# Two-mixer decoder on one core: the last down product by halves of the tokens, its squares and sums on VectorE, the sample outputs stored as 64 short rows

## The chip, the core and the metric

The kernel runs on one core of one Trainium2 chip. Its engines are TensorE (matmuls; "PE" in the profile, and "PEld" for its weight loads), VectorE (DVE), ScalarE (ACT), GpSimd (POOL) and SyncE (SP, which here only issues DMAs). The metric is device time in microseconds. Before the change it is 1491.82 us, the median of 3 runs (1491.81 to 1492.68).

## The reference, cut to what matters

Two layers of a decoder are computed for one prompt of 512 tokens and for 8 decode samples of one token each, everything in float32. Each layer is a mixer (attention and pooling in the first, gated delta rule in the second) and a SwiGLU feed-forward part. At the end comes the norm that this change is about:

```python
xp = xp + _swiglu(_rmsnorm(xp, norm_ffn[layer]), w_ffn_gate[layer], w_ffn_up[layer], w_ffn_down[layer])
xs = xs + _swiglu(_rmsnorm(xs, norm_ffn[layer]), w_ffn_gate[layer], w_ffn_up[layer], w_ffn_down[layer])
...
y_prompt = _rmsnorm(xp, norm_final)      # (1, 512, 1024)
y_sample = _rmsnorm(xs, norm_final)      # (8, 1, 1024)
```

An rmsnorm divides each token's 1024 features by the root of the mean of their squares and multiplies by a weight for each feature.

## The kernel before

All 520 tokens (512 of the prompt, then 8 samples) lie side by side as columns: the stream `xT` has 8 tiles of 128 features by 520 tokens. A product makes one such tile: for each 128-row block of the weight it multiplies in three parts (`w_hi` by `g_hi`, `w_hi` by `g_lo`, `w_lo` by `g_hi`, a float32 split in two), and every 128x128 weight block meets the tokens in two halves of `TH` = 260 columns, which go to two neighbouring banks of the PSUM tensor `acc`. Products are numbered through the whole kernel; the last is `N_ALL - 1`, on slot 1 (banks 2 and 3 of `acc`). The down products of the last feed-forward part sum over 6 blocks, so each is 6 x 2 x 3 = 36 matmuls (line 738), each with a weight load of its own.

Ahead of each product SP loads its weight tile (line 553), ScalarE rounds it to `w_hi` (line 1477) and VectorE makes `w_lo` (line 1888). `product` waits for `w_hi` at its start and for `w_lo` only ahead of its third part. VectorE then adds the finished tile to the stream (line 1900, `add_to_stream`). For the final norm (`norm_tile` with k = 4) ScalarE squares the tile into `sq` (line 1490) and writes `y_fin`, the tile times the norm's weight (line 1492); GpSimd adds the squares to `ssum` (line 2558, `add_squares`).

After the last product come, in this order on each engine:

- TensorE waits for the eighth `y_fin` and turns the outputs back to tokens by features, by 8 transposes for each block of 128 tokens (line 1466): blocks 0, 1 and 2, then the sums of squares of each token by 5 float32 matmuls of `ssum` against a column of ones (line 1460), then block 3 (once VectorE has read block 0 out of the banks) and the block of the 8 samples.
- ScalarE loads the table with the logarithm (line 1867), waits for the sums, makes the factor of each token in `r_tok` by `Ln` and `Exp` (lines 1872 and 1875, apart for prompt and samples), and scales blocks 1 and 3 (line 1879).
- VectorE scales blocks 0, 2 and the samples (line 2540).
- SP stores block after block as soon as each is scaled: four stores of 512 KB with rows of 4096 bytes (line 710) and one of 8 rows of 4096 bytes for the samples (line 712). Then it waits for all stores, and the kernel ends.

Of the kernel before, what the change touches and what calls it, by code (L numbers as in the profile page):

```python
# [14 lines left out]
F32 = mybir.dt.float32  # L15
F32R = mybir.dt.float32r
ALU = mybir.AluOpType
# [3 lines left out]
P = 128  # L21
# [155 lines left out]
def build(nc, a, o):  # L177

    ctx = ExitStack()
    with ctx:  # L180
# [142 lines left out]
        with ExitStack() as s:  # L323
            y_fin = sb("y_fin", [KD, T], F32, s)
            y_tok = sb("y_tok", [QB + 1, D_MODEL], F32, s)
            r_tok = sb("r_tok", 2 * (QB + 1), F32, s)

# [163 lines left out]
        for g in range(4):  # L491
# [41 lines left out]
            "pe": ["y0", "y1", "y2", "sums", "y3", "y4"], "act": ["ln", "ln_s", "rstd", "rstd_s", "y_tok1", "y_tok3"],  # L533
            "dve": ["y_tok0", "y_tok2", "y_tok4"]}.items()}
# [13 lines left out]
        def _(sp):  # L548
# [157 lines left out]
            for b in range(QB + 1):  # L706
                copier = fin["act" if b in (1, 3) else "dve"]
                sp.wait_ge(copier.sem, copier.at(f"y_tok{b}"))
                if b < QB:
                    sp.dma_start(o["y_prompt"][0, b * P:(b + 1) * P, :], y_tok[:, b]).then_inc(y_stored, 16)  # L710
                else:
                    sp.dma_start(o["y_sample"].rearrange("b t d -> (b t) d"), y_tok[0:NS, b]).then_inc(y_stored, 16)

            sp.wait_ge(y_stored, 16 * (QB + 1))
# [10 lines left out]
        def _(pe):  # L725
# [27 lines left out]
            def ffn(k, base, g_base):  # L753
                product(base, 0, KD, h_hi, h_lo, **normed(k))
                norm_sum(k)
                product(base + 1, 1, KD, h_hi, h_lo)
                for part, kt in enumerate(PARTS):
                    with pe.Fori(0 if part else 1, kt) as i:
                        product(base + 2 * i, 0, KD, h_hi, h_lo)
                        product(base + 2 * i + 1, 1, KD, h_hi, h_lo)  # L760
                    base += 2 * kt
                    with pe.Fori(0, KD // 2) as i:
                        product(base + 2 * i, 0, kt, g_hi, g_lo, lambda j: (g_hi_made, g_base + j + 1), lambda j: (g_lo_made, g_base + j + 1))
                        product(base + 2 * i + 1, 1, kt, g_hi, g_lo)
                    base += KD
                    g_base += kt
# [683 lines left out]
            banks = [acc[:, 0:2], acc[:, 2:4], aux[:, 0:2], acc[:, 0:2], acc[:, 2:4]]  # L1450
            pe.wait_ge(y_fin_made, KD)
            pe.wait_ge(acc_read, N_ALL)
            pe.wait_ge(rstd_made, 4)
            for b in range(QB + 1):
                rows_b = P if b < QB else NS
                if b == 3:
                    pe.wait_ge(ss_added, KD * 5)
                    for c in range(QB + 1):
                        rows_c = P if c < QB else NS
                        mm = nc.tensor.matmul(aux[0:rows_c, 2, 2 * c:2 * c + 2], ssum[:, c * P:c * P + rows_c], ones[:, 0:2], start=True, stop=True)  # L1460
                    Z.done("sums", mm)
                    pe.wait_ge(fd.sem, fd.at("y_tok0"))
                if b == 4:
                    pe.wait_ge(fa.sem, fa.at("y_tok1"))
                for m in range(KD):
                    tr = nc.tensor.transpose(banks[b][0:rows_b, m // 4, (m % 4) * P:(m % 4 + 1) * P], y_fin[:, m, b * P:b * P + rows_b], ident)
                Z.done(f"y{b}", tr)
# [3 lines left out]
        def _(act):  # L1471
# [10 lines left out]
            def norm_tile(k, m, slot, x_sem, x_at):  # L1482

                if k or not isinstance(m, int) or m >= 2:
# [5 lines left out]
                nc.scalar.activation(sq[:, slot], xT[:, m], ACT.Square).then_inc(sq_made, 1)  # L1490
                if k == 4:
                    nc.scalar.activation(y_fin[:, m], xT[:, m], ACT.Copy, scale=gamma(k, m)).then_inc(y_fin_made, 1)
# [374 lines left out]
            nc.scalar.preload_act_table_set("natural_log_exp_and_others")  # L1867
            act.wait_ge(zp.sem, zp.at("sums"))
            for name, fn, src_t, kw in (("ln", ACT.Ln, aux[:, 2], dict(bias=eps_col, scale=1.0 / D_MODEL)), ("rstd", ACT.Exp, r_tok, dict(scale=-0.5))):
                if name == "rstd":  # L1870
                    act.wait_ge(Z.sem, Z.at("ln_s"))
                Z.done(name, nc.scalar.activation(r_tok[:, 0:2 * QB], src_t[:, 0:2 * QB], fn, **kw))
                if name == "ln":
                    kw = dict(bias=eps_col[0:NS], scale=1.0 / D_MODEL)
                Z.done(name + "_s", nc.scalar.activation(r_tok[0:NS, 2 * QB:2 * QB + 2], src_t[0:NS, 2 * QB:2 * QB + 2], fn, **kw))
            act.wait_ge(Z.sem, Z.at("rstd_s"))
            for b in (1, 3):
                act.wait_ge(zp.sem, zp.at(f"y{b}"))
                Z.done(f"y_tok{b}", nc.scalar.activation(y_tok[:, b], (acc[:, 2:4] if b == 1 else acc[:, 0:2]).rearrange("p a t -> p (a t)"),
                                                         ACT.Copy, scale=r_tok[:, 2 * b:2 * b + 1]))  # L1880
# [3 lines left out]
        def _(dve):  # L1884
# [13 lines left out]
            def add_to_stream(n, m, slot):  # L1898
                dve.wait_ge(acc_full, n + 1)
                nc.vector.tensor_tensor(halves(xT[:, m]), accv(slot), halves(xT[:, m]), ALU.add).then_inc(acc_read, 1)  # L1900

# [634 lines left out]
            dve.wait_ge(za.sem, za.at("rstd_s"))  # L2536
            for b, bank in ((0, acc[:, 0:2]), (2, aux[:, 0:2]), (4, acc[:, 2:4])):
                rows_b = P if b < QB else NS
                dve.wait_ge(zp.sem, zp.at(f"y{b}"))
                Z.done(f"y_tok{b}", nc.vector.tensor_scalar(y_tok[0:rows_b, b], bank[0:rows_b].rearrange("p a t -> p (a t)"),  # L2540
                                                            r_tok[0:rows_b, 2 * b:2 * b + 1], None, ALU.mult))
# [3 lines left out]
        def _(pool):  # L2545
            def add_squares(k):
# [5 lines left out]
                def add(i):  # L2552
                    for s in range(2):
                        before = KD * k + 2 * i + s
                        pool.wait_ge(sq_made, before + 1)
                        if k or s or not isinstance(i, int):
# [4 lines left out]
                with pool.Fori(1, KD // 2) as i:  # L2561
                    add(i)

# [152 lines left out]
```

## Time and profile before

| what | us |
|---|---|
| time, median of 3 runs | 1491.82 |
| span of the profiled execution | 1490.2 |
| what lies around the span (time less span) | 1.6 |
| PE busy in the span | 1433.7 (96%) |
| DVE busy | 809.9 (54%) |
| ACT busy | 576.5 (39%) |
| POOL busy | 194.1 (13%) |
| end of the last product to the end of the span | 15.4 |

The median of the runs and the span come from different executions; the time of the profiled execution is taken as its span and the 1.6 us that the runs have around it. All times within the profile are counted from the start of the span. The share of the whole span says that TensorE is busy nearly always; the change touches only the last 20 us, so the rows below are nearly all from there.

### The profile page before, as it was taken

What the parts mean: (1) busy time and instruction counts of PE and PEld (TensorE: products, weight loads), DVE (VectorE), ACT (ScalarE), POOL (GpSimd) and SP (SyncE); (2) the same over time, 40 slices, a digit from 0 to 9 for tenths busy, and PEclk for the clock granted to TensorE, in tenths of its full rate; (3) what the DMA queues carried; (4) which work ended last, traced back from release to release, by engine and by line L of the source; (5) the groups of instructions that cost most, each with busy time, mean ns of one, the idle gap of its engine ahead of it and who ended that gap; (6) DMA issues with size and microseconds to landing.
All of it is one profiled execution on the core that took longest, in us unless ns stands there. A gap on an engine that the chain in (4) does not pass through costs nothing.

```text
span 1490.2 us, 29605 instructions
## 1 busy us (share of the span) xinstructions
PE 1433.7 (96%) x11476; PEld 1387.1 (93%) x11476; DVE 809.9 (54%) x1323; ACT 576.5 (39%) x1001; POOL 194.1 (13%) x192
## 2 busy tenths in 40 slices
PE   6999999999999999998999999999999999999997
PEld 5997889999999999997998888899999999999997
DVE  5576545444344334576777877766644434443443
ACT  4213224322122222446676666665442212222234
POOL 4600002200000000112322222230210000000002
PEclk8999999999999999999999999999999999999999
DMA  5563224653455333222122221233332323232322
GB/s 178 131 157 86 54 69 127 207 187 109 151 173 171 97 86 93 74 72 57 36 70 74 70 62 48 55 88 85 103 98 84 99 86 97 85 99 85 88 78 90
DMA packets 241366, 147.52 MB, mean 99 GB/s; under 512 B 5884, under 2 KB 238865, under 8 KB 240868
## 3 DMA queue, kind: packets, MB, share of 16 engines
q1 hardware_dynamic: 239376, 140.61, 32.7%
q0 software_dynamic: 1584, 5.70, 1.2%
q8 instruction: 45, 0.74, 0.2%
q10 hardware_dynamic: 332, 0.24, 0.1%
q14 instruction: 29, 0.24, 0.0%
HBM read 137.35 MB, written 26.36 MB: 110 GB/s over the span
## 4 chain that ended last, share of the span: by engine, by line
PE 85%; DVE 8%; issue 3%; ACT 2%; DMA 1%; SPq 0%; DVEq 0%; ACTq 0%
PE acc L738 58%; PE acc L1056 9%; DVE y L2254 2%; PE acc L870 1%; PE aux L919 1%; PE aux L1173 1%; PE aux L1201 1%; PE aux L947 1%; PE aux L1210 1%; PE aux L1178 1%; DVE w_lo L1888 1%; DVE h_lo L1895 1%; PE acc L983 1%; PE acc L984 1%; PE aux L1203 1%
## 5 line engine op out<-in xcount | busy, mean ns | idle before, releaser
L1888 DVE TENSOR_TENSOR w_lo<-w_raw,w_hi 128x1024 fp32r<-128x1024 f32 x200 | 261.8, 1309 | 124.7 <-ACT w_hi L1477 118.2
L1477 ACT ACTIVATE w_hi<-w_raw 128x1024 fp32r<-128x1024 f32 x200 | 209.8, 1049 | 211.9 <-PE acc L738 186.9
L738 PE MATMUL acc<-h_hi,w_hi 128*128 128x260 f32 x1600 | 211.6, 284 | 4.9 <-ACT h_hi L1489 4.0
L738 PE MATMUL acc<-h_lo,w_hi 128*128 128x260 f32 x1600 | 210.3, 284 | 0.7 <-DVE h_lo L1895 0.7
L738 PE MATMUL acc<-h_hi,w_lo 128*128 128x260 f32 x1600 | 208.5, 283 | 0.0
L738 PEld LDWEIGHTS acc<-h_hi,w_hi 128*128 128x128 f32 x1600 | 199.6, 189 | 6.8 <-ACT h_hi L1489 5.2
L738 PEld LDWEIGHTS acc<-h_lo,w_hi 128*128 128x128 f32 x1600 | 200.1, 190 | 1.5 <-DVE h_lo L1895 1.5
L738 PEld LDWEIGHTS acc<-h_hi,w_lo 128*128 128x128 f32 x1600 | 199.2, 189 | 0.0
L2558 POOL TENSOR_TENSOR ssum<-ssum,sq 128x520 f32<-128x520 f32 x40 | 56.2, 1405 | 823.7 <-issue 708.2
L738 PE MATMUL acc<-g_hi,w_hi 128*128 128x260 f32 x896 | 119.3, 284 | 7.7 <-ACT g_hi L1516 5.0
L738 PEld LDWEIGHTS acc<-g_hi,w_hi 128*128 128x128 f32 x896 | 111.6, 188 | 10.3 <-ACT g_hi L1516 6.3
L738 PE MATMUL acc<-g_hi,w_lo 128*128 128x260 f32 x896 | 116.9, 282 | 0.0
L738 PE MATMUL acc<-g_lo,w_hi 128*128 128x260 f32 x896 | 116.9, 282 | 0.0
L1516 ACT ACTIVATE g_hi<-gu 128x520 f32 (+1 forms) x44 | 28.1, 639 | 218.0 <-DVE gu L1920 218.0
L1900 DVE TENSOR_TENSOR xT<-acc,xT 128x520 f32 (+1 forms) x64 | 44.6, 697 | 123.4 <-PE acc L738 122.0
L738 PEld LDWEIGHTS acc<-g_hi,w_lo 128*128 128x128 f32 x896 | 111.4, 188 | 0.0
L738 PEld LDWEIGHTS acc<-g_lo,w_hi 128*128 128x128 f32 x896 | 111.3, 188 | 0.0
L1512 ACT ACTIVATE gate_s<-gate_n 128x520 f32<-128x520 f32 x44 | 28.2, 642 | 145.5 <-DVE gate_n L1905 145.5
L1905 DVE TENSOR_TENSOR up_n<-acc,rstd 128x520 f32<-128x520 f32 x44 | 30.8, 699 | 91.2 <-PE acc L738 91.2
L1056 PE MATMUL acc<-h_hi,w_hi 128*128 128x260 f32 x512 | 78.7, 300 | 0.1
L1056 PE MATMUL acc<-h_lo,w_hi 128*128 128x260 f32 x512 | 78.6, 298 | 0.0
L1056 PE MATMUL acc<-h_hi,w_lo 128*128 128x260 f32 x512 | 74.9, 291 | 0.0
(421 smaller groups left out, 1982.3 us busy)
## 6 DMA issues: line engine op xcount, KB each, us to landing
w_raw<-in_w_ffn_gate SPq DMA_DIRECT2D x44, 512.0 KB, 3.8
w_raw<-in_w_ffn_up SPq DMA_DIRECT2D x44, 512.0 KB, 3.8
w_raw<-in_w_ffn_down SPq DMA_DIRECT2D x32, 512.0 KB, 3.8
w_raw<-in_w_in_c SPq DMA_DIRECT2D x32, 512.0 KB, 4.1
w_raw<-in_w_in_a SPq DMA_DIRECT2D x16, 512.0 KB, 5.9
w_raw<-in_w_ffn_down SPq DMA_DIRECT2D x16, 384.0 KB, 3.4
w_raw<-in_w_out_a SPq DMA_DIRECT2D x8, 512.0 KB, 4.3
s_in<-in_state_gdn SPq DMA_DIRECT2D x8, 512.0 KB, 4.3
```

The lines of the kernel that those rows point to most:

```text
L738: last = nc.tensor.matmul(acc[:, 2 * slot + b, 0:TH], w[:, slot, k * P:(k + 1) * P], x[:, k, b * TH:(b + 1) * TH], start=part == 0 and k == 0,
L870: last = nc.tensor.matmul(acc[:, b, 0:TH], w[:, n % 2, k * P:(k + 1) * P], x[:, k, b * TH:(b + 1) * TH], start=j % 6 == 0 and k == 0, stop ...
L919: A.done(f"scores{h}{b}", nc.tensor.matmul(aux[:, b % 2, 0:(b + 1) * P], zT[rows_h, h // 2, b * P:(b + 1) * P], zT[rows_h, 4 + h // 2, 0:( ...
L1056: last = nc.tensor.matmul(acc[:, 2 * slot + b, 0:TH], w[:, slot, k * P:(k + 1) * P], x[:, k, b * TH:(b + 1) * TH], start=j == 0 and k == 0 ...
L1477: nc.scalar.activation(w_hi[:, slot], w_raw[:, slot], ACT.Copy).then_inc(w_hi_made, 1)
L1512: nc.scalar.activation(gate_s[:], gate_n[:], ACT.Silu).then_inc(silu_made, 1)
L1516: nc.scalar.activation(g_hi[:, i], gu[:], ACT.Copy).then_inc(g_hi_made, 1)
L1888: nc.vector.tensor_tensor(w_lo[:, slot], w_raw[:, slot], w_hi[:, slot].bitcast(F32), ALU.subtract).then_inc(w_lo_made, 1)
L1900: nc.vector.tensor_tensor(halves(xT[:, m]), accv(slot), halves(xT[:, m]), ALU.add).then_inc(acc_read, 1)
L1905: nc.vector.tensor_tensor(halves(out), accv(slot), halves(rstd), ALU.mult).then_inc(acc_read, 1)
L2254: stage.done(f"tap_{name}{i}", nc.vector.scalar_tensor_tensor(y[:, r, 0:SEQ], zc[:, zslot, i:i + SEQ], column(wconv[:, i], r * GH + h), y[ ...
L2558: nc.gpsimd.tensor_tensor(ssum[:], ssum[:], sq[:, s], ALU.add).then_inc(ss_added, 1)
```

## The change

The last product is made by a function of its own, `product_by_halves`: it waits for `w_hi` and `w_lo` at its start, makes all 18 matmuls of the first 260 tokens, signals `half`, and then the 18 of the other 260. The second to last product and the last are taken out of TensorE's loop for this. VectorE's `add_last` adds each half when it is there and makes its squares and its part of `ssum` too, which ScalarE and GpSimd no longer do for this tile. The sums of squares of blocks 0 and 1 follow straight on the last product, then the transposes of what is there, then the other sums. The samples go another way: `s_tok` takes the samples' 8 columns of `ssum` and of the 8 `y_fin` tiles, so that one matmul and one transpose give 64 rows (sample by feature tile) of 128 features, which are scaled by ScalarE and stored as 64 rows of 512 bytes, first of all stores. Blocks 2 and 3 are scaled in halves of 512 features by ScalarE and VectorE side by side, and stored by four stores with rows of 2048 bytes. The table load of ScalarE moves ahead of the last tile. GpSimd's loop over the squares has one iteration less and its last pair written out, in all five norms.

```diff
+            def product_by_halves(n, slot, kt, xh, xl):
+                pe.wait_ge(acc_read, n - 1)
+                pe.wait_ge(w_hi_made, n + 1)
+                pe.wait_ge(w_lo_made, n + 1)
+                for b in range(2):
+                    for part, (w, x) in enumerate(((w_hi, xh), (w_hi, xl), (w_lo, xh))):
+                        for k in range(kt):
+                            last = nc.tensor.matmul(acc[:, 2 * slot + b, 0:TH], w[:, slot, k * P:(k + 1) * P],
+                                                    x[:, k, b * TH:(b + 1) * TH], start=part == 0 and k == 0,
+                                                    stop=part == 2 and k == kt - 1)
+                    if b == 0:
+                        fin["pe"].done("half", last)
+                last.then_inc(acc_full, 1)
...
+            def add_last(m, slot):
+                Z, half = fin["dve"], (slice(0, TH), slice(TH, T))
+                def squares(x, waits):
+                    for at in waits:
+                        dve.wait_ge(*at)
+                    Z.done(f"sq_{'ab'[x]}", nc.vector.tensor_tensor(sq[:, 1, half[x]], xT[:, m, half[x]], xT[:, m, half[x]], ALU.mult))
+                    dve.wait_ge(Z.sem, Z.at(f"sq_{'ab'[x]}"))
+                    dve.wait_ge(ss_added, KD * 5 - 1)
+                    Z.done(f"ss_{'ab'[x]}", nc.vector.tensor_tensor(ssum[:, half[x]], ssum[:, half[x]], sq[:, 1, half[x]], ALU.add))
+                dve.wait_ge(fin["pe"].sem, fin["pe"].at("half"))
+                Z.done("add_a", nc.vector.tensor_tensor(xT[:, m, half[0]], acc[:, 2 * slot, 0:TH], xT[:, m, half[0]], ALU.add))
+                squares(0, [(Z.sem, Z.at("add_a")), (ss_added, KD * 5 - 2)])
+                dve.wait_ge(acc_full, N_ALL)
+                nc.vector.tensor_tensor(xT[:, m, half[1]], acc[:, 2 * slot + 1, 0:TH], xT[:, m, half[1]], ALU.add).then_inc(acc_read, 1)
+                squares(1, [(acc_read, N_ALL)])
+                dve.wait_ge(Z.sem, Z.at("ss_b"))
+                Z.done("ss_s", nc.vector.tensor_copy(s_tok[:, 0]..., ssum[:, SEQ:T]... broadcast))
+                dve.wait_ge(y_fin_made, KD)
+                Z.done("y_s", nc.vector.tensor_copy(s_tok[:, 1, 0:KD * NS]..., y_fin[:, :, SEQ:T]...))
...
+            banks = [aux[:, 0:2], aux[:, 2:4], acc[:, 0:2], acc[:, 2:4]]
+            pe.wait_ge(fd.sem, fd.at("ss_a"))
+            token_sums(range(2))
+            pe.wait_ge(rstd_made, 4)
+            pe.wait_ge(y_fin_made, KD - 1)
+            turn_y(0, range(KD - 1))
+            turn_y(1, range(4))
+            pe.wait_ge(fd.sem, fd.at("ss_b"))
+            token_sums(range(2, QB))
+            pe.wait_ge(fd.sem, fd.at("ss_s"))
+            Z.done("sums", nc.tensor.matmul(acc[:, 2, 2 * QB:2 * QB + 2], s_tok[:, 0], ones[:, 0:2], start=True, stop=True))
+            pe.wait_ge(fd.sem, fd.at("y_s"))
+            Z.done("ys", nc.tensor.transpose(acc[0:KD * NS, 2, P:2 * P], s_tok[:, 1, 0:KD * NS], ident))
+            Z.done("y0", turn_y(0, [KD - 1]))
+            Z.done("y1", turn_y(1, range(4, KD)))
             pe.wait_ge(acc_read, N_ALL)
+            Z.done("y2", turn_y(2, range(KD)))
+            Z.done("y3_high", turn_y(3, range(4, KD)))
+            pe.wait_ge(fa.sem, fa.at("ys"))
+            Z.done("y3_low", turn_y(3, range(4)))
...
+            act.wait_ge(zp.sem, zp.at("ys"))
+            Z.done("ln", nc.scalar.activation(r_tok[:], acc[:, 2, 0:2 * (QB + 1)], ACT.Ln, bias=eps_col, scale=1.0 / D_MODEL))
+            act.wait_ge(Z.sem, Z.at("ln"))
+            Z.done("rstd", nc.scalar.activation(r_tok[:], r_tok[:], ACT.Exp, scale=-0.5))
+            act.wait_ge(Z.sem, Z.at("rstd"))
+            keep_y("ys", "ys", KD * NS, QB, acc[0:KD * NS, 2, P:2 * P], slice(0, P))
+            keep_y("y1", "y1", P, 1, aux[:, 2:4].rearrange("p a t -> p (a t)"), slice(0, D_MODEL))
+            keep_y("y2_low", "y2", P, 2, acc[:, 0], slice(0, D_MODEL // 2))
+            keep_y("y3_high", "y3_high", P, 3, acc[:, 3], slice(D_MODEL // 2, D_MODEL))
...
+            sp.dma_start(o["y_sample"].rearrange("b t (m p) -> (b t m) p", p=P), y_tok[0:KD * NS, QB, 0:P]).then_inc(y_stored, 16)
+            store("dve", "y0", 0, whole)
+            store("act", "y1", 1, whole)
+            store("act", "y2_low", 2, low)
+            store("dve", "y2_high", 2, high)
+            store("act", "y3_high", 3, high)
+            store("dve", "y3_low", 3, low)
```

VectorE scales blocks `y0` (1024 features), `y2_high` and `y3_low` (512 each) in the same way, each after its transposes.

## Rows read from the trace of the kernel before

**Rows 1.** The chain that ended last, 1466 to 1490.2: start us, us, what.

```profile
1465.89 8.89 PE acc L738 x74
...
1474.81 0.71 DVE xT L1900
...
1476.91 1.97 PE acc L1466 x16
...
1479.75 0.93 PE aux L1460 x10
...
1481.47 1.29 DVE y_tok L2540
...
1486.27 1.27 DVE y_tok L2540
```

**Rows 2.** Timeline, 1466 to 1491: start us, us, engine, line, operation, tiles, count.

```profile
1469.36 1.22 DVE L1888 TENSOR_TENSOR w_lo<-w_raw,w_hi 128x1024 fp32r<-128x1024 f32 x1 [2.38 <-ACT w_hi L1477]
1470.17 1.51 PEld L738 LDWEIGHTS acc<-g_hi,w_hi 128*128 128x128 f32 x12
...
1472.09 1.31 POOL L2558 TENSOR_TENSOR ssum<-ssum,sq 128x520 f32<-128x520 f32 x1 [2.93 <-ACT sq L1490]
1473.05 1.52 PEld L738 LDWEIGHTS acc<-g_hi,w_lo 128*128 128x128 f32 x12
...
1476.14 0.71 ACT L1492 ACTIVATE y_fin<-xT,par 128x520 f32<-128x520 f32 x1
...
1478.60 0.91 PEld L1466 LDWEIGHTS aux<-const,y_fin 128*128 128x128 f32 x8
...
1479.48 1.08 PEld L1460 LDWEIGHTS aux<-const,ssum 128*128 128x128 f32 x10
...
1480.70 0.27 ACT L1872 ACTIVATE r_tok<-aux,const 128x8 f32<-128x8 f32 x1 [2.54 <-PE aux L1460]
...
1481.14 0.21 ACT L1872 ACTIVATE r_tok<-r_tok 128x8 f32<-128x8 f32 x1
```

**Rows 3.** Timeline of SP's queue: the stores of the outputs.

```profile
1482.78 3.25 SPq L710 DMA_DIRECT2D out_y_prompt<-y_tok  x4
1487.57 0.31 SPq L712 DMA_DIRECT2D out_y_sample<-y_tok  x1
```

**Rows 4.** Windows: stretch, length, engines' busy us (count), PEclk, DMA share, GB/s.

```profile
1476.90:1478.60 1.70, 1.69 (x15) 1.69 (x16) 0.00 (x0) 1.26 (x1) 0.71 (x1) 1.00 0.00 0
...
1480.70:1482.80 2.10, 0.00 (x0) 0.00 (x0) 1.33 (x2) 1.82 (x5) 0.00 (x0) 1.00 0.00 0
1482.80:1486.30 3.50, 3.42 (x16) 2.34 (x16) 1.18 (x2) 1.11 (x1) 0.00 (x0) 0.55 0.77 308
```

**Rows 5.** Finer windows over the stores, same columns.

```profile
1483.60:1483.70 0.10, 0.10 (x3) 0.10 (x2) 0.10 (x1) 0.00 (x0) 0.00 (x0) 0.50 0.80 328
...
1488.90:1489.00 0.10, 0.00 (x0) 0.00 (x0) 0.00 (x0) 0.00 (x0) 0.00 (x0) 1.00 0.99 164
...
1489.40:1489.60 0.20, 0.00 (x0) 0.00 (x0) 0.00 (x0) 0.00 (x0) 0.00 (x0) 1.00 0.01 0
```

**Rows 6.** Windows: four prompt stores in flight; a gdn_sample store, rows of 512 bytes.

```profile
1483.70:1488.70 5.00, 2.53 (x12) 1.45 (x10) 1.52 (x2) 1.11 (x1) 0.00 (x0) 0.72 1.02 406
...
1014.80:1016.40 1.60, 1.60 (x16) 1.60 (x15) 1.60 (x3) 0.00 (x0) 0.00 (x0) 1.00 0.97 290
```

**Rows 7.** Groups by shape on VectorE: busy us, mean ns, idle before.

```profile
L2126 DVE TENSOR_TENSOR o_tok<-aux,att_col 128x256 f32<-128x256 f32 x8 | 3.4, 424 | 13.2 <-PE aux L947 9.0 <-issue 4.2
...
L2275 DVE COPY t_all<-tw 128x128 f32<-128x128 f32 x8 | 1.7, 216 | 0.0
```

**Rows 8.** Timeline of VectorE, two short operations, the second waiting for the first.

```profile
824.10 0.17 DVE L2383 TENSOR_TENSOR kv_cols<-sm,aux 128x24 f32<-128x24 f32 x1
824.30 0.16 DVE L2386 TENSOR_TENSOR sm<-kv_cols,aux 128x8 f32<-128x8 f32 x1
```

**Rows 9.** DMA issues: KB each, us from issue to landing.

```profile
out_gdn_sample<-s_in SPq DMA_DIRECT2D x8, 512.0 KB, 3.4
```

More of the change, by code:

```diff
@@ L326, in build @@
             r_tok = sb("r_tok", 2 * (QB + 1), F32, s)
+            s_tok = sb("s_tok", [2, P], F32, s)
         acc = ctx.enter_context(nc.psum_tensor("acc", [P, 4, 512], F32))
@@ L532, in build @@
         fin = {e: Steps(sem(f"fin_{e}"), n) for e, n in {
-            "pe": ["y0", "y1", "y2", "sums", "y3", "y4"], "act": ["ln", "ln_s", "rstd", "rstd_s", "y_tok1", "y_tok3"],
-            "dve": ["y_tok0", "y_tok2", "y_tok4"]}.items()}
+            "pe": ["half", "sums", "ys", "y0", "y1", "y2", "y3_high", "y3_low"],
+            "act": ["ln", "rstd", "ys", "y1", "y2_low", "y3_high"],
+            "dve": ["add_a", "sq_a", "ss_a", "sq_b", "ss_b", "ss_s", "y_s", "y0", "y2_high", "y3_low"]}.items()}
         w_in_a, w_out_a = a["w_in_a"][0], a["w_out_a"][0]
@@ new lines, in turn_y, with token_sums @@
+            def turn_y(b, tiles):
+                for m in tiles:
+                    tr = nc.tensor.transpose(banks[b][:, m // 4, (m % 4) * P:(m % 4 + 1) * P], y_fin[:, m, b * P:(b + 1) * P], ident)
+                return tr
+            def token_sums(chunks):
+                for c in chunks:
+                    mm = nc.tensor.matmul(acc[:, 2, 2 * c:2 * c + 2], ssum[:, c * P:(c + 1) * P], ones[:, 0:2], start=True, stop=True)
+                return mm
+            pe.wait_ge(fd.sem, fd.at("ss_a"))
@@ L1482, in norm_tile @@
             def norm_tile(k, m, slot, x_sem, x_at):
-                if k or not isinstance(m, int) or m >= 2:
+                final = k == 4 and isinstance(m, int) and m == KD - 1
+                if final:
+                    nc.scalar.preload_act_table_set("natural_log_exp_and_others")
+                elif k or not isinstance(m, int) or m >= 2:
                     act.wait_ge(ss_added, KD * k + m - 1)
@@ L1866, in _, with keep_y @@
             Z, zp = fin["act"], fin["pe"]
[L1867 to L1880, printed above, removed]
+            def keep_y(name, done, rows_b, b, src, cols):
+                act.wait_ge(zp.sem, zp.at(done))
+                Z.done(name, nc.scalar.activation(y_tok[0:rows_b, b, cols], src, ACT.Copy, scale=r_tok[0:rows_b, 2 * b:2 * b + 1]))
+            act.wait_ge(zp.sem, zp.at("ys"))
[7 more added lines that the diff above has]
+            keep_y("y3_high", "y3_high", P, 3, acc[:, 3], slice(D_MODEL // 2, D_MODEL))
         @block.vector
@@ L1898, in add_to_stream @@
             def add_to_stream(n, m, slot):
+                if isinstance(n, int) and n == N_ALL - 1:
+                    add_last(m, slot)
+                    return
                 dve.wait_ge(acc_full, n + 1)
                 nc.vector.tensor_tensor(halves(xT[:, m]), accv(slot), halves(xT[:, m]), ALU.add).then_inc(acc_read, 1)
+            def add_last(m, slot):
[14 more added lines that the diff above has]
+                dve.wait_ge(Z.sem, Z.at("ss_b"))
+                Z.done("ss_s", nc.vector.tensor_copy(s_tok[:, 0].rearrange("p (r t m) -> p r t m", t=NS, m=KD),
+                                                     ssum[:, SEQ:T].unsqueeze(1).unsqueeze(3).to_broadcast([P, 2, NS, KD])))
+                dve.wait_ge(y_fin_made, KD)
+                Z.done("y_s", nc.vector.tensor_copy(s_tok[:, 1, 0:KD * NS].rearrange("p (t m) -> p t m", m=KD), y_fin[:, :, SEQ:T].rearrange("p m t -> p t m")))
             def scaled(out, n, slot):
@@ L2550, in add_squares, with add @@
                 pool.wait_ge(ss_clear, k + 1)
-                def add(i):
-                    for s in range(2):
+                def add(i, slots=2):
+                    for s in range(slots):
                         before = KD * k + 2 * i + s
                         pool.wait_ge(sq_made, before + 1)
-                        if k or s or not isinstance(i, int):
+                        if k or s or not isinstance(i, int) or i:
                             pool.wait_ge(ss_added, before)
@@ L2560, in add_squares @@
                 add(0)
-                with pool.Fori(1, KD // 2) as i:
+                with pool.Fori(1, KD // 2 - 1) as i:
                     add(i)
+                add(KD // 2 - 1, 1 if k == 4 else 2)
             add_squares(0)
```

52 lines of the change are left out of this document (19 added, 33 removed).

## The prediction

> **What bounds the kernel now.** I read the page first. TensorE is busy for 96% of the span, but nothing in the change takes a matmul of the products away, so only what comes after the last product can become shorter. I then read the chain of waits over the last 25 us [rows 1]. The last matmuls end at 1474.8, and the chain goes on over add, square, `y_fin`, 24 transposes, the sums, the factors and the scaling of block 0, which ends at 1482.76. The chain then names block 3's and the samples' transposes at half clock and the samples' scaling at 1486.27. The third view, the windows over the stores, says otherwise. The first packet of data leaves at about 1483.6, the DMA engines are then full (share 1.02, 406 GB/s) up to the last data at about 1489.0, and the last small packets, the completion signals, come at about 1489.43 [rows 5, 6]. So from 1483.6 on the end is set by 2.13 MB that have to leave: 5.37 us. All work of the engines after 1482.8 is hidden behind them. Two things set the end: when the first 512 KB can be issued (1482.78, [rows 3]), and how fast the stores leave.
>
> The span's end lies 0.77 us after the last signal, and I leave that as it is. I make the sum against the profiled execution: span 1490.2, around it 1.6 us, together 1491.8 as the median is. A difference in the span is taken as one in the time.
>
> **The last product.** It now waits for `w_lo` at its start. The weight loads of this product begin at 1470.17, and `w_lo` is done at 1469.36 + 1.22 = 1470.58 [rows 2]. With 0.06 us for the signal (as from `y_fin` at 1476.14 + 0.71 to the transposes at 1476.91, [rows 1, 2]) the first load goes at 1470.64: **0.47 us later**. Before, this wait was covered by two parts of the product, 24 matmuls or 2.88 us. The number of matmuls and loads stays at 36, at (1473.05 - 1470.17) / 24 = 0.12 us each [rows 2]. The add of the second half starts 0.47 us after the old add at 1474.81, at 1475.28; the first half is there 18 x 0.12 = 2.16 us earlier, at 1473.1.
>
> **VectorE's new work.** The trace has no operation of 260 columns. The nearest row is 0.424 us for 256 columns, and 520 columns take 0.70 [rows 7, 1]; I take 0.43 for add, multiply and add alike. A wait for its own result costs 0.03 us (824.10 + 0.17 to 824.30, [rows 8]). First half: 1473.1 + 3 x 0.43 + 2 x 0.03 = 1474.5, hidden behind the second half, and GpSimd's add of the tile before ends at 1473.4 [rows 2], ahead of the step that needs it. Second half: 1475.28 + 0.43 + 0.03 + 0.43 + 0.03 + 0.43 = 1476.63. The copy `ss_s` is like the 128x128 copy of 0.216, to 1476.88, and `y_s` is smaller, to about 1477.1. ScalarE's `y_fin`, without the square ahead of it, takes 0.71 from 1475.80 to 1476.51 [rows 2], in time for `y_s`. The table load (1.3 us) goes into ScalarE's idle time of 3 us before the last tile; without that cover it would delay `y_fin`. GpSimd's square (1.3 us) is gone from a place where nothing waited.
>
> **TensorE.** Its last load of the product is at 1474.84. Then come 4 records for two sums (10 records from 1479.48 in 1.08 us, 0.11 each) and 11 transposes (8 from 1478.60 to 1479.48, 0.11 each, [rows 2]): 15 x 0.11 = 1.65, to 1476.6. This work was behind the last `y_fin` and now lies beside VectorE's 1.35 us. The wait for `ss_b` then holds it to 1476.63 + 0.06 = 1476.69, and behind this wait stand the samples' sum, `ys`, and the rest of blocks 0 and 1. From there 4 + 2 records (0.67) and the transpose of `ys`, 0.36 from its load to its end (the last load of block 2 at about 1479.37, the end at 1479.75 less signals, [rows 1, 2]): 1477.71. `y0` and `y1` follow 0.11 and 0.55 us later, within the time that ScalarE takes for the factors.
>
> **Factors and block 0.** `Ln` 0.27 and `Exp` 0.21 [rows 2], once instead of twice, with 0.04 and 0.03 ahead of them: 1478.26. VectorE scales block 0 in 1.29 [rows 1], with 0.03 ahead: 1479.57; SP issues at **1479.60**, against 1482.78. That is -3.18 us. The samples' store stands ahead of it in SP's queue. It is ready at about 1478.55, its issue takes about 0.3 (as [rows 3], 0.31), so block 0 doesn't wait for it. Block 1 is ready at about 1479.6. The halves of blocks 2 and 3 follow at a little over half of 1.29 each, the last at about 1481. SP issues one store each 0.42 us or so, the last at 1481.7, while the DMA engines have work up to 1485.8. So the other six stores, their scaling and the 12 transposes of blocks 2 and 3 are hidden; were they 2 us late nothing would change.
>
> **The stores.** The bytes stay. Half of them now go as 2048-byte rows, which the trace doesn't show in a store from this queue. Bounds: like 4096-byte rows at 406 GB/s (cost 0), or like 512-byte rows at 290 GB/s [rows 6] (1.05 MB in 3.62 instead of 2.58 us, +1.04). A line through both in time for one row (28.2 ns at 512 B, 161.4 ns at 4096 B) gives 85.3 ns at 2048 B, 384 GB/s: I take **+0.15**. The Trainium skill ("DMA: Bandwidth & Descriptors", Specifications) has transfers at line rate from 512 B on; by it this term is 0 and the sum 0.15 lower, but the 290 GB/s of the 512-byte rows here don't agree with it.
>
> The samples' 8 rows came last. Prompt data ended at about 1488.97, the samples' signals at 1489.43: they were the last 0.45 us [rows 5]. They now leave first, 64 rows on all engines, a second ahead of the large stores' data: **-0.45**. Bounds: 0, if the prompt's own signals take as long, and -0.45.
>
> Sum: -3.18 + 0.15 - 0.45 = -3.48 us; the waits of VectorE for two signals at once may add 0.05. I forecast **-3.4 us: 1491.8 - 3.4 = 1488.4**.
>
> GpSimd's loop with its last pair written out (its adds wait 2.9 us for each square, [rows 2]) and TensorE's with 72 matmuls written out cost nothing. The second would cost if instructions came late; the chain shows 74 matmuls over several ends of a loop without a gap [rows 1].
>
> **Rivals.**
>
> 1. *Short rows leave slowly.* The halves of blocks 2 and 3 drain at 290 instead of 384 GB/s: -3.4 + 0.9 = -2.5, **1489.3**. For it: 512-byte rows do lose 29%. Against: the loss is one for each row, and there are a quarter as many for the same bytes.
> 2. *TensorE's clock falls to 1.2 GHz ahead of block 0.* It did so in the old tail: 0.55 after the idle 2.1 us from 1480.7, with transposes at twice their time [rows 4]. If it falls as early as 1475, the 22 records up to `ys` take 0.11 more each: -3.4 + 2.4 = -1.0, **1490.8**. Against: the idle 2.1 us from 1474.8 left it at 1.00 [rows 4], and the new order has no such gap, only 0.4 ahead of the last product.
> 3. *The samples' signals were not what ended it, and a wait or two more than counted in VectorE's chain*: -0.45 not gained and 0.3 lost, -2.65, **1489.2**.
> 4. *Slower: short stores don't overlap.* A 512 KB store of short rows lands after 3.4 us [rows 9], of which 1.8 are data at 290 GB/s, so 1.6 are fixed. If each of the four half stores paid that alone, +6.4: -3.4 + 6.4 = +3.0, **1494.8**. It decides the sign from 0.85 us each. Against: the second to fourth store and the 32 KB of the samples followed without a gap at 406 GB/s [rows 6]. The Trainium skill ("DMA: Bandwidth & Descriptors", Bandwidth) asks for 1 MiB or more in one DMA, and its Anatomy section has about 2.0 us fixed for each; by these four half stores would be 8 us, if nothing overlapped.
> 5. *The halves make the product slower*: 18 matmuls in a row into one bank instead of two in turn. If each cost 0.1 us more, +3.6, and the result is **1492.0**. Transposes run four in a row into one bank at full rate, but they don't accumulate.
>
> **How the numbers follow.** A measurement of this kernel tells about 0.2%, 3.0 us, from no change, so my -3.4 lies close to that line. Chances: the forecast 0.60 (from -4.1 to -3.0), rival 1 0.10, rival 2 0.08, rival 3 0.17, rival 4 0.03, rival 5 0.02. Faster by over 0.2%: the forecast's 0.60. Within 0.2%: rivals 1, 2, 3 and 5, 0.37. Slower by over 0.2%: rival 4, 0.03. The range goes from 1487.7 (the product's start not held, short rows free, block 0 ready 0.1 earlier) to 1490.3, which holds rivals 1 and 3 and cuts rivals 2, 4 and 5 off.
>
> **What would show it.** In the profile after: weight loads of the last product from 1470.64 on; VectorE's add, square and sum of 0.43 each, the last ending at 1476.6; TensorE without a gap of over 0.1 from the last product to block 3, at a clock of 1.00; the store of block 0 issued at 1479.6; the DMA share at 1.0 from 1480.4 to about 1485.9, with no smaller one over the half stores beyond 384 GB/s; the span's end 0.8 us later. The forecast is wrong if block 0's store is issued after 1480.2, if the DMA share falls between the stores, or if the completion signals still come 0.4 us after the data.

## Result and the profile after

In the first comparison the changed kernel took 1486.61 us (median of 4 runs, 1485.96 to 1488.46) against 1492.24 for the one before: ratio 0.9954, 95% interval 0.9938 to 0.9970. That is 5.6 us less, where 3.4 were forecast, and the time lies below the forecast range. The one of these runs that was profiled took 1488.46 us, and its tail, the stretch from the last product to the end, is what was forecast. The kernel is faster in every later comparison too, by 2.7 to 3.9 us by the ratios. What follows is about both: why the tail came out to a few hundredths of a microsecond, and how far the other two microseconds can be traced.

The span of the profiled execution is 1486.6 us, and the time around it 1.8. Its timeline from the last `w_lo` on (start us, us, engine, line, operation, tiles, count); these rows answer to [rows 2], [rows 3] and [rows 8]:

```profile
1469.27 1.23 DVE L1932 TENSOR_TENSOR w_lo<-w_raw,w_hi 128x1024 fp32r<-128x1024 f32 x1 [2.38 <-ACT w_hi L1517]
...
1470.61 0.78 PEld L759 LDWEIGHTS acc<-g_hi,w_hi 128*128 128x128 f32 x6 [0.47 <-issue]
...
1473.09 0.43 DVE L1962 TENSOR_TENSOR xT<-acc,xT 128x260 f32<-128x260 f32 x1 [1.98 <-PE acc L759]
...
1475.24 0.43 DVE L1965 TENSOR_TENSOR xT<-acc,xT 128x260 f32<-128x260 f32 x1 [0.79 <-PE acc L759]
1475.29 1.27 PEld L1481 LDWEIGHTS aux<-const,y_fin 128*128 128x128 f32 x11
...
1475.70 0.43 DVE L1956 TENSOR_TENSOR sq<-xT 128x260 f32<-128x260 f32 x1
1475.70 0.73 ACT L1536 ACTIVATE y_fin<-xT,par 128x520 f32<-128x520 f32 x1 [1.94 <-DVE xT L1965]
1476.16 0.43 DVE L1959 TENSOR_TENSOR ssum<-ssum,sq 128x260 f32<-128x260 f32 x1
...
1476.64 0.52 PEld L1486 LDWEIGHTS acc<-const,ssum 128*128 128x128 f32 x4
...
1477.65 0.27 ACT L1917 ACTIVATE r_tok<-acc,const 128x10 f32<-128x10 f32 x1 [1.22 <-PE acc L1500]
...
1478.20 1.28 DVE L2612 TENSOR_SCALAR y_tok<-aux,r_tok 128x1024 f32<-128x1024 f32 x1 [1.22 <-ACT r_tok L1919]
...
1478.59 0.55 SPq L714 DMA_DIRECT2D out_y_sample<-y_tok  x1
...
1479.51 4.32 SPq L710 DMA_DIRECT2D out_y_prompt<-y_tok  x6
```

The last product starts 0.11 us after `w_lo` and TensorE's loads stood idle 0.47 for it. VectorE's three steps of 0.43 end at 1476.59. TensorE had finished what it could do meanwhile by 1476.56. Block 0's store is issued at 1479.51. The windows over TensorE's tail and over the stores of the same kernel (stretch, length, busy us of PE, PEld, DVE, ACT, POOL, then PEclk, DMA share, GB/s), which answer to [rows 4] and [rows 5, 6]:

```profile
1475.20:1480.00 4.80, 4.71 (x43) 4.38 (x42) 3.44 (x7) 3.01 (x6) 0.00 (x0) 1.00 0.03 6
1480.40:1482.90 2.50, 0.00 (x0) 0.00 (x0) 0.40 (x1) 0.31 (x1) 0.00 (x0) 1.00 1.00 401
1482.90:1485.40 2.50, 0.00 (x0) 0.00 (x0) 0.00 (x0) 0.00 (x0) 0.00 (x0) 0.68 0.99 380
...
1485.60:1485.80 0.20, 0.00 (x0) 0.00 (x0) 0.00 (x0) 0.00 (x0) 0.00 (x0) 0.50 0.58 215
1485.80:1485.90 0.10, 0.00 (x0) 0.00 (x0) 0.00 (x0) 0.00 (x0) 0.00 (x0) 0.50 0.01 0
```

The DMA engines are full in both halves. 4096-byte rows leave at 401 GB/s, 2048-byte rows at 380 (384 were worked out). The last signals follow the data at once. The clock stays at 1.00 as long as TensorE works and falls to half rate when it is done.

Since the stages ahead differ from one execution to the next (below), I measure the tail from a fixed event: from the end of the last `w_lo` to the end of the span. Before: 1470.59 to 1490.20, **19.61 us**. After: 1470.50 to 1486.64, **16.14 us**. The clock is at 1.00 in both up to the first large store. Of the 3.47 between them, 3.19 are the earlier issue of the first 512 KB (12.20 us after `w_lo` before, 9.01 after). The data takes 0.15 more (5.32, then 5.47), and the time from the last prompt data to the span's end is 0.43 less (1.23, then 0.80).

### The profile page after: what moved, and what is told of

Its sections match the earlier page's. It is cut to its first block, busy times and chain, and to the rows that moved or that the text cites. A ratio compares the mean times of both kernels' runs of the same rounds, so it can differ in the third digit from the quotient of the medians.

```text
span 1486.6 us, 29574 instructions
## 1 busy us (share of the span) xinstructions
PE 1428.3 (96%) x11469; PEld 1383.0 (93%) x11469; DVE 810.8 (55%) x1330; ACT 576.4 (39%) x1000; POOL 192.8 (13%) x191
## 4 chain that ended last, share of the span: by engine, by line
PE 84%; DVE 8%; issue 3%; ACT 2%; DMA 1%; SPq 0%; DVEq 0%; ACTq 0%
PE acc L746 57%; PE acc L1083 9%; DVE y L2325 2%; PE acc L897 1%; PE aux L946 1%; PE aux L1228 1%; PE aux L1200 1%; PE aux L1237 1%; PE aux L974 1%; DVE w_lo L1932 1%; PE aux L1205 1%; ACT w_hi L1517 1%; PE aux L1230 1%; PE acc L1010 1%; PE acc L1011 0%
```

## Experiments

There are eighteen more runs. Eight are unchanged copies of one of the two kernels. Nine, three of the copies among them, have one execution each and tell only the tail. All tails here are from the last `w_lo` to the end of the span, of the one profiled execution of each.

**First: the same again, and GpSimd's part alone.** Two of the four are unchanged copies. `pool_only` is the kernel before with this edit, `after_old_pool` the changed kernel with it undone in the first four norms:

```diff
-                with pool.Fori(1, KD // 2) as i:
+                with pool.Fori(1, KD // 2 - 1) as i:
                     add(i)
+                add(KD // 2 - 1, 2)
```

> The kernel before, unchanged, against itself: the floor of the comparison. Its profile shows how much the times of the stages ahead of the tail differ from one execution to the next. Theory A (the 3.5 us beyond the forecast are differences ahead of the tail that any execution of any of the kernels can have): the ratio is 1.000, but the runs spread by 2 us or more. Theory B (something in the edit makes the stages ahead of the tail shorter): ratio 1.000 and a spread under 1 us, as in the four runs of before so far (1491.81 to 1492.68).

> The changed kernel again. The tail alone accounts for -3.6 us (span 1490.2 to 1486.6 in the two profiled executions, with the last product's start 0.1 us apart). Theory A: over more runs the mean difference comes down to -3.5 +- 0.7 us (ratio 0.9977). Theory B: it stays at about -5.6 us (ratio 0.996), the extra 2 us ahead of the tail.

> The kernel before with one part of the edit: GpSimd's loop over the squares has one iteration less and its last pair written out, in all five norms; no part of the computation is changed. Theory A: ratio 1.000. Theory B, if the extra comes from GpSimd's code: about -2 us, ratio 0.9985.

> The changed kernel with GpSimd's loop as before in the first four norms; only the last norm leaves its eighth tile to VectorE. Theory A: as the changed kernel, -3.5 us. Theory B, if the extra comes from GpSimd's code: -3.5 us where the changed kernel has -5.6.

| kernel | time, median (runs) | ratio to before, 95% | span | tail |
|---|---|---|---|---|
| same_before | 1491.23 (12) | 0.9985 (0.9974 to 0.9996) | 1490.3 | 21.21 |
| pool_only | 1493.71 (11) | 1.0004 (0.9994 to 1.0014) | 1492.0 | 21.21 |
| same_after | 1489.09 (9) | 0.9974 (0.9964 to 0.9985) | 1488.0 | 16.15 |
| after_old_pool | 1489.84 (11) | 0.9976 (0.9967 to 0.9985) | 1488.2 | 16.17 |
| before, same chip | 1493.24 (33) | | | |

Three things follow. GpSimd's rewritten loop does nothing. An unchanged copy of before came out at 0.9985, with an interval that doesn't hold 1: ratios here have to be read with some 0.15% beside the interval. And the old tail has a second length, 21.21 us. It is seen in the timeline of `same_before`:

```profile
1475.43 3.28 PEld L1466 LDWEIGHTS acc<-const,y_fin 128*128 128x128 f32 x16 [2.35 <-ACT y_fin L1492]
1475.43 3.56 PE L1466 MATMUL acc<-const,y_fin 128*128 128x128 f32 x16 [2.14 <-ACT y_fin L1492]
1478.69 0.94 PEld L1466 LDWEIGHTS aux<-const,y_fin 128*128 128x128 f32 x8
...
1482.89 3.50 SPq L710 DMA_DIRECT2D out_y_prompt<-y_tok  x4
```

and in its windows:

```profile
1475.40:1477.20 1.80, 1.77 (x9) 1.77 (x10) 0.00 (x0) 1.28 (x1) 0.73 (x1) 0.50 0.00 0
1477.20:1479.20 2.00, 2.00 (x13) 2.00 (x13) 0.00 (x0) 0.00 (x0) 0.00 (x0) 0.62 0.00 0
1479.20:1480.80 1.60, 1.57 (x17) 1.46 (x14) 0.00 (x0) 0.00 (x0) 0.00 (x0) 1.00 0.00 0
```

The same 2.1 us of idle TensorE ahead of the transposes, but here the granted clock is 0.50, 1.2 GHz, when they start, and 16 of them take 3.3 us where they took 1.7. The first store is issued 1.59 us later after `w_lo`, and everything behind it shifts with it. In the execution I had predicted from, the clock was still at 1.00 [rows 4].

The stages ahead of the tail differ in the same way. The windows over one stretch of the first layer, in the kernel before:

```profile
198.00:224.00 26.00, 23.15 (x172) 21.52 (x172) 8.69 (x20) 5.65 (x12) 1.77 (x2) 0.93 0.31 99
```

and in its copy `same_before`:

```profile
198.00:224.00 26.00, 23.79 (x191) 22.23 (x192) 10.09 (x19) 7.14 (x15) 1.56 (x2) 1.00 0.33 102
```

The same code did 191 matmuls in this stretch in one execution and 172 in the other. The clock fell there once (0.93), after a wait for a small DMA that was itself 0.65 us longer (1.90 instead of 1.25 us). By the end of this stretch the copy is 2.9 us ahead, of which it had 0.55 at its start. The last `w_lo` ended between 1467.7 and 1474.3 us in the profiles of this study, with no order by kernel (the two ends are `no_halves` and `early_y0`, one profile each): the changed kernel's four are at 1470.5, 1471.8, 1471.2 and 1472.3, six of the kernel before at 1470.6, 1469.1, 1469.7, 1471.9, 1471.9 and 1471.2. The time goes with the clock over the whole execution: of the 35 timed executions of the changed kernel, the 14 with a mean granted clock of 0.988 or more took 1487.9 us in the mean, the 17 with 0.986 or less 1490.3.

**The clock in the old tail.** If the idle time makes the clock fall, filling it should keep it up:

```diff
             banks = [acc[:, 0:2], acc[:, 2:4], aux[:, 0:2], acc[:, 0:2], acc[:, 2:4]]
+            for _ in range(16):
+                nc.tensor.transpose(aux[:, 3, 0:P], ident, ident)
             pe.wait_ge(y_fin_made, KD)
```

> The kernel before with 16 transposes of the identity into an unused bank, between the last product and the wait for the last output tile, where TensorE stood idle for 2.1 us; their result is not used. Theory A (the old tail has two lengths, 19.6 and 21.2 us from the last w_lo to the end of the span, the longer when TensorE's clock falls to 1.2 GHz ahead of the transposes; the profiled executions so far were 19.6 once and 21.2 twice): with the gap filled the clock stays at 1.00 and the tail is 19.6, not 21.2; over many runs about 1 us less than the kernel before, ratio 0.9993. Theory B (the longer tail comes from elsewhere, the clock follows it): the tail is still 21.2 in most executions, ratio 1.000.

Measured: 1492.22 (12 runs) against 1493.08, ratio 0.9995 (0.9986 to 1.0003), tail 19.64 us. Its windows show the clock through the filled gap and the transposes:

```profile
1476.80:1479.20 2.40, 2.12 (x20) 1.88 (x18) 0.70 (x1) 1.19 (x2) 0.47 (x1) 1.00 0.01 3
1479.20:1481.20 2.00, 1.88 (x17) 1.89 (x18) 0.00 (x0) 1.35 (x2) 0.81 (x1) 1.00 0.00 0
```

This fits, but one profile alone can't show it, since 19.6 also occurs without the fill; the ratio is in the forecast direction and not clear of 1. Two of the 12 executions had 2.6 and 2.8 us around their span, where 1.8 is usual; by the spans alone the filled kernel is 0.9 +- 1.1 us shorter, which isn't clear of 0 either.

**One part at a time in the new tail.** `late_lo` moves the wait for `w_lo`:

```diff
                 pe.wait_ge(w_hi_made, n + 1)
-                pe.wait_ge(w_lo_made, n + 1)
                 for b in range(2):
                     for part, (w, x) in enumerate(((w_hi, xh), (w_hi, xl), (w_lo, xh))):
+                        if part == 2 and b == 0:
+                            pe.wait_ge(w_lo_made, n + 1)
```

> The changed kernel, but the last product waits for w_lo only ahead of its third part in the first half. If the early wait costs what its 0.47 us of idle TensorE say, block 0's store is issued 0.45 us earlier and the tail from the last w_lo is 15.7 instead of 16.15 us. If something else holds the store (VectorE's chain, the factors), it stays at 16.15.

Tail 15.60 us: -0.55. The whole idle time of 0.47 was on the path, and 0.07 more: without the wait a load of 0.19 us starts 0.12 after the one ahead of it, so it overlaps it by 0.07.

`early_y0` lets both engines scale block 0, and stores it in two:

```diff
-            sp.dma_start(o["y_sample"]...)
-            store("dve", "y0", 0, whole)
-            store("act", "y1", 1, whole)
+            store("act", "y0_high", 0, high)
+            store("dve", "y0_low", 0, low)
+            sp.wait_ge(fin["act"].sem, fin["act"].at("ys"))
+            sp.dma_start(o["y_sample"]...)
+            sp.wait_ge(fin["act"].sem, fin["act"].at("y1_high"))
+            store("dve", "y1_low", 1, whole)
```

> The changed kernel, but block 0 is scaled by ScalarE and VectorE in halves side by side and stored as two stores, ahead of the samples'; block 1 is scaled in halves too. Theory 1 (the end follows the first large store, the DMA engines being full from then on): the first store is issued 0.6 us earlier and the tail is 15.55 to 15.65 instead of 16.15. Theory 2 (something later sets the end): 16.1.

Tail 15.97 us, -0.17, though the first store was issued 0.60 us earlier (8.41 after `w_lo`). The windows over its stores show a part of where the rest went:

```profile
1483.70:1484.60 0.90, 0.00 (x0) 0.00 (x0) 0.90 (x2) 0.90 (x2) 0.00 (x0) 1.00 1.03 387
1484.60:1485.30 0.70, 0.00 (x0) 0.00 (x0) 0.12 (x1) 0.04 (x1) 0.00 (x0) 1.00 0.80 272
1485.30:1489.30 4.00, 0.00 (x0) 0.00 (x0) 0.00 (x0) 0.00 (x0) 0.00 (x0) 0.79 0.99 383
```

A hole behind block 0: the share falls to 0.80, though the samples' small rows leave in it. SP spent 0.55 us on issuing them, and block 1's store stood behind that. Block 1 was scaled by 9.2 us after `w_lo`, its store was issued at 9.96 and its first data came at 10.98, when all of block 0's had left. The hole is worth about 0.14 us (0.7 us at 0.80, an estimate), so the rest of the 0.43 isn't accounted for by it alone; the samples' bytes and block 0's 2048-byte rows now lie in the full stretch too. So "full from the first store on" holds only while the next store is issued in time. In the changed kernel the samples' store comes 0.92 us ahead of block 0's and delays nothing.

`samples_last` moves that store to the end of SP's list:

```diff
-            sp.wait_ge(fin["act"].sem, fin["act"].at("ys"))
-            sp.dma_start(o["y_sample"]...)
...
             store("dve", "y3_low", 3, low)
+            sp.wait_ge(fin["act"].sem, fin["act"].at("ys"))
+            sp.dma_start(o["y_sample"]...)
```

> The changed kernel with the 64 short rows of the samples stored last instead of first. Theory 1 (it was the place in the queue that cost 0.45 us): tail 16.6. Theory 2 (it was the shape: 8 long rows read from 8 neighbouring partitions by few DMA engines, packets of 0.3 to 0.57 us): with 64 rows at the end the tail is 16.15 to 16.3.

Tail 16.45 us, +0.30. With the same 64 rows the place in the queue costs 0.30. In the old kernel, 8 rows of 4096 bytes at the end cost 0.43 to 0.45, so up to 0.15 of that was the shape.

`whole_rows` stores blocks 2 and 3 with one store each, after both halves are scaled:

```diff
-            store("act", "y2_low", 2, low)
-            store("dve", "y2_high", 2, high)
-            store("act", "y3_high", 3, high)
-            store("dve", "y3_low", 3, low)
+            sp.wait_ge(fin["act"].sem, fin["act"].at("y2_low"))
+            store("dve", "y2_high", 2, whole)
+            sp.wait_ge(fin["act"].sem, fin["act"].at("y3_high"))
+            store("dve", "y3_low", 3, whole)
```

> The changed kernel with blocks 2 and 3 stored whole, rows of 4096 bytes, each after both its halves are scaled. If 2048-byte rows drain at 384 instead of 406 GB/s as the line through the two sizes says, and nothing else sets the end, the tail is 16.0 instead of 16.15. If the later issue of the whole stores leaves the DMA engines empty for a moment, 16.15 or more.

Tail 15.99 us, -0.15, with the first store issued at the same time: the price of the 2048-byte rows, as worked out. (The run also has two stores fewer, and the two prices aren't told apart.)

**Without the halves, and without VectorE's squares.** `no_halves` makes the last product with the ordinary function and lets `add_last` work on the whole tile. `old_squares` gives in addition the square back to ScalarE and the sum to GpSimd.

```diff
-                        product_by_halves(N_ALL - 1, 1, kt, g_hi, g_lo)
+                        product(N_ALL - 1, 1, kt, g_hi, g_lo)
...
-            pe.wait_ge(fd.sem, fd.at("ss_a"))
-            token_sums(range(2))
...
-            token_sums(range(2, QB))
+            token_sums(range(QB))
```

> The changed kernel without the halves: the last product is made as all others (w_lo awaited ahead of its third part), VectorE adds, squares and sums the whole tile in three steps of 0.70 us, and all four sums of the prompt's blocks come after them. The early wait's 0.5 us is given back, VectorE's chain is 3 x 0.27 = 0.8 longer, and two of the sums (4 records, 0.45) move onto the path: if the path is as worked out, the tail from the last w_lo is 16.15 - 0.5 + 0.8 + 0.45 = 16.9. If the halves brought nothing, 16.1 or less.

> As the kernel without the halves, but ScalarE squares the last tile and GpSimd adds it to the sums, as before the change. After the add (0.70) come a square of 0.64 and GpSimd's 1.3 us in place of VectorE's two 0.70: with the signals 0.65 longer than the kernel without halves, so a tail of 17.5. The whole rest of the old-to-new difference (19.6 to 17.5) would then be the order of TensorE's work, the samples' short rows and the first store. If GpSimd's add was what the old tail waited for, the tail would be 19 or more.

Tails 16.84 and 17.52 us. The chain after the last product in `old_squares` (timeline):

```profile
1474.23 0.70 DVE L1958 TENSOR_TENSOR xT<-acc,xT 128x520 f32<-128x520 f32 x1 [3.62 <-PE acc L746]
1475.03 0.64 ACT L1532 ACTIVATE sq<-xT 128x520 f32<-128x520 f32 x1 [1.76 <-DVE xT L1958]
...
1475.74 1.29 POOL L2621 TENSOR_TENSOR ssum<-ssum,sq 128x520 f32<-128x520 f32 x1 [3.01 <-ACT sq L1532]
1477.06 0.23 DVE L1960 COPY s_tok<-ssum 128x128 f32<-128x128 f32 x1 [2.13 <-POOL ssum L2621]
```

So the 3.47 us split like this: the halves 0.70 (16.84 less 16.14, what is left of them after the 0.55 of the early wait), VectorE's squares and sums 0.68, and the new order of the tail 2.09 (19.61 less 17.52): sums and factors ahead of the transposes of blocks 2 and 3, transposes beside the squares, the samples first. Of the 2.09, 1.82 are the earlier first large store (12.20 us after `w_lo` before, 10.38 in `old_squares`). The parts of the new order weren't run one by one, but for the samples' place. The largest part is the one that the change's short description names least.

**A better version.** `best` has the late wait, blocks 0 and 1 scaled by both engines, and the samples' store behind that of block 2's first half.

> The changed kernel with w_lo awaited late, block 0 scaled in halves by ScalarE and VectorE and stored as two stores, and the samples' store behind that of block 2's first half, where SP's 0.55 us for it doesn't hold up block 1. Late w_lo gave -0.55 (tail 15.60); the earlier first store should give 0.6 less 0.1 for shorter rows now that no gap opens in the DMA engines: tail 15.1, 1.05 us below the changed kernel. If gaps come again, 15.4. Against the kernel before the ratio should be 0.9965 to 0.997, within the spread that the executions have.

Measured: 1487.60 us (9 runs) against 1493.68, ratio 0.9964 (0.9951 to 0.9976), tail 15.32 us, 0.82 below the changed kernel and 0.2 above the 15.1 expected. Its stores in the timeline:

```profile
1477.01 1.83 SPq L710 DMA_DIRECT2D out_y_prompt<-y_tok  x4
...
1478.89 1.17 SPq L718 DMA_DIRECT2D out_y_sample<-y_tok  x1
...
1480.11 1.59 SPq L710 DMA_DIRECT2D out_y_prompt<-y_tok  x3
```

and its windows:

```profile
1478.00:1480.60 2.60, 0.01 (x1) 0.00 (x0) 1.03 (x2) 0.95 (x2) 0.00 (x0) 1.00 1.02 392
1480.60:1483.20 2.60, 0.00 (x0) 0.00 (x0) 0.00 (x0) 0.00 (x0) 0.00 (x0) 0.58 0.99 362
```

No hole is left, but the second half runs at 362 GB/s. All nine executions of `best` have 2.0 to 2.1 us around their span, as `early_y0` has (2.0), where the changed kernel has 1.8: of the 0.82 us, 0.2 is lost again outside the span, and no run shows why. By the ratios alone `best` can't be told from the changed kernel; by the tail, less these 0.2 us, it is 0.6 ahead.

**How long is the old tail, and how large the change.** Copies of both kernels, unchanged.

> The kernel before, unchanged, for its tail and for the floor of the comparison. Theory A: the tail is 19.6 or 21.2 us, nothing between, by whether TensorE's clock is at 1.00 or at half rate in the transposes after the idle 2.1 us; ratio to itself within 0.15% of 1, as 0.9985 before. Theory B: other lengths appear too, then the tail has a cause beside the clock.

> As the other copy of the kernel before: the tail 19.6 or 21.2 us.

> The changed kernel again. Theory A: tail 16.15 us with the clock at 1.00, as in all three profiles so far, and a ratio between 0.9965 and 0.9977, which is -3.5 us and 1.6 us more for each execution of before whose clock fell; the first comparison's 0.9954 was a favourable draw of the 3 us that the stages ahead of the tail differ by. Theory C (the change gives 6 us or more): 0.9955 again.

> As the other copy of the changed kernel: tail 16.15 us, ratio 0.9965 to 0.9977; the difference between the two copies is what the comparison can't resolve.

> The kernel before, once more, for the length of its tail: 21.1 to 21.2 us if the clock is at half rate in the transposes of blocks 0 to 2, 19.6 if it is at 1.00.

> The kernel before, once more: tail 19.6 or 21.2 us by the clock.

| kernel | time, median (runs) | ratio to before, 95% | tail |
|---|---|---|---|
| before_a | 1493.49 (11) | 1.0002 (0.9993 to 1.0011) | 21.20 |
| before_b | 1494.80 (1) | | 21.11 |
| before_c | 1493.35 (1) | | 19.61 |
| before_d | 1492.55 (1) | | 19.54 |
| after_a | 1489.80 (11) | 0.9982 (0.9972 to 0.9992) | 16.16 |
| after_b | 1489.30 (11) | 0.9974 (0.9965 to 0.9983) | 16.14 |

The ratio of `after_a`, 0.9982, lies outside the 0.9965 to 0.9977 that was expected, that of its copy inside. With the first profile, `same_before` and `pool_only` (whose tail is the old one) there are seven old tails. Three are 19.5 to 19.6 us, four 21.1 to 21.2, and nothing lies between. In all four long ones the granted clock went to half rate 6.1 to 6.3 us after `w_lo`, just ahead of the first transposes. The four profiled tails of the changed kernel are 16.14 to 16.16 us, and no profile shows the clock falling in a new tail while TensorE had work.

The change is thus worth 19.6 - 16.15 = 3.5 us in one kind of execution and 21.2 - 16.15 = 5.0 in the other, in the mean of the seven 4.35. All timed executions together: 35 of the changed kernel, mean 1489.1; 122 of before, mean 1492.9; difference 3.8 +- 0.6 us (1.96 times the standard error), with a spread (standard deviation) of 1.5 and 1.7 us from one execution to the next. The four comparisons of the changed kernel gave 0.9954, 0.9974, 0.9982 and 0.9974. The first, of 4 runs on each side, was the far one; without its eight executions the difference is 3.5 us.

## Why the prediction was right in the tail and wrong in the number

- *The last product waits for `w_lo`, 0.47 us.* Nearly right: counted from `w_lo`, its first load comes 0.53 us later than before, as the signal took 0.11 and not 0.06. The idle time of 0.47 is the same number by chance: it starts where the load ahead ends, and the wait's whole price is the 0.55 of `late_lo`.
- *VectorE's steps of 0.43, ending at 1476.63.* Right: 1476.59. TensorE's 15 records beside them: to 1476.56 where 1476.6 was worked out.
- *Block 0's store at 1479.60.* Right: 1479.51, of which 0.09 is the earlier start of the stage. Counted from `w_lo` it is issued 3.19 us earlier than before, worked out as 3.18.
- *2048-byte rows +0.15.* Right: 380 GB/s, and -0.15 with whole rows.
- *The samples' signals -0.45.* Right: 0.43, though the place in the queue, which was taken for the whole cause, is 0.30 of it (`samples_last`).
- *All else hidden behind the stores.* Right, with less margin than I gave it: SP issues a store in 0.36 to 0.42 us only while the queue is short. The half stores took 0.65 to 1.2 us each, so that the last was issued at 1483.18 and not 1481.7. It isn't the row size: the two whole stores in their place took 0.72 and 1.14 (`whole_rows`). In `early_y0` a late issue did open a hole.
- *Rivals.* 1: no, 380 and not 290 GB/s. 3: no. 4: no, the half stores ran into each other at a share of 0.99. The six large stores had all their data out 6.3 us after the first was issued, so the fixed times of one and another didn't add up. 5: no, the 36 weight loads took 4.38 us from the first to the end of the last, and 4.39 before. 2, the clock at half rate ahead of block 0: in no profile of the new tail, but its mechanism is what lengthens the old one.
- *The time.* Wrong: 1486.61 is outside 1487.7 to 1490.3. The step that failed is the one that made a time of the tail's gain: "I make the sum against the profiled execution: span 1490.2, around it 1.6 us" and "A difference in the span is taken as one in the time", with the range built on it. Its bounds held only costs of the new tail, and took all that lies ahead of the tail, and the old tail, as the same in every execution. The runs showed a spread of about 1.7 us in the time of one execution, which 3 runs within 0.9 us had not let me see. The profiles showed the last `w_lo` ending between 1467.7 and 1474.3 us. What lies around the span is 1.8 us in the executions of both kernels (1.76 to 1.90), not 1.6.
- *The old tail.* It is 1.6 us longer in four of seven profiles. The rows had shown one idle 2.1 us that left the clock at 1.00 and a later one that lowered it [rows 4]. I used the first against a rival and did not ask how often it could end like the second. The Trainium skill ("TensorE: Matmul & The Clock Gate", Part 1) has the gate that lowers TensorE's clock running on its own, not started with the kernel, so that the same code meets it differently from run to run; the two lengths of one tail agree.

The two terms touch different numbers. The changed kernel's own time, 1486.61, can't be low because of the old tail: the forecast started from an execution whose old tail was the short one, and all profiled new tails are of one length. So, as far as the profiles tell, the 1.8 us between 1488.4 and 1486.61 lie ahead of the tail. The profiled one of the four executions took 1488.46 us, the other three 1486.0 to 1487.0 (not profiled). That the profiled one hit 1488.4 is partly luck, since its `w_lo` ended only 0.09 us from that of the execution before, where up to 6.6 us occur. All four had a mean granted clock of 0.988 or 0.989; only 10 of the other 31 executions of this kernel have 0.988 or more. The medians of the three later comparisons, 1489.09, 1489.80 and 1489.30, are inside the range. Why the first four were so fast stays open: three of them took 1487.04 us or less, and of the other 31 only one did, so it may be more than a draw.

The old tail's second length belongs to the difference of the two kernels, and was missing from it: 1.6 us in four of seven profiles, 0.9 us in their mean. How much of the first comparison's 5.6 us it was isn't known, as no profile shows the tails of its four timed executions of the kernel before. That the idle gap makes the clock fall is well supported (always at the same place, never in a tail without the gap) but not proved: `before_fill` moved the median the expected way by less than its uncertainty. Open is also how often the long tail comes in all executions. The mean of 3.8 us, or 3.5 without the first comparison, would fit a smaller share than four in seven; within their errors both fit.

## What to carry to other kernels

When a kernel ends in stores that fill the DMA engines, its end is the issue of the first large store plus the bytes: move work behind that issue, don't let the next store's issue stand behind a small one, and don't leave the smallest transfer for last. An idle gap of TensorE ahead of a short chain of transposes can cost more than its length, and one profile doesn't tell how often. For a change of 0.2%, take a second profile of the kernel before, and measure the changed stretch from a fixed event in it. A forecast of the time needs the spread of the part that doesn't change in its range, beside the costs of the part that does.

## What the runs showed of the hardware

- SP takes longer to issue a store behind others: 0.36 us for the first 512 KB, 0.65 to 1.2 us for 256 KB behind two to five others, and 0.72 and 1.14 for 512 KB in the same places. The samples' 32 KB took 0.31 us as 8 rows and 0.55 as 64, and 1.17 behind a full queue.
- From the issue of the first large store to its data 0.86 us, in old and new tails.
- The granted clock fell to 1.2 GHz at the transposes after the same 2.1 us of idle TensorE in four profiles of seven, and cost 1.6 us. In `old_squares` an idle 1.7 us of TensorE ahead of the sums left it at 2.4 GHz.
